# Decoder step on one core: the sample state of the scan updated by two wide VectorE operations a step in place of eight narrow ones

## The edit

`step` becomes one multiplication of the whole 128 x 1024 slot by the decays (one value for each partition and tile, broadcast along the 128 values), a wait for its completion, and one addition of all eight outer products from PSUM. The eight outer products are now signalled once a step, and ScalarE begins them when the step before has been added. `xb` keeps its size; its two halves are no longer used in turn.

```diff
             def outers(v):
                 g, k, _ = where(v)
                 act.wait_ge(on_rows, v + 1)
+                if v:
+                    act.wait_ge(stepped, v)
                 for n in range(HC):
-                    q = v * PAIRS + n // OUT
-                    if n % OUT == 0 and q >= 2:
-                        act.wait_ge(stepped, q - 1)
                     ch = (k % 2) * HC + n
-                    ins = act.activation(xb[:, q % 2, n % OUT, :], pbs[:, 0, n // (HC // G2)], ACT.Copy,
+                    ins = act.activation(xb[:, n // 4, n % 4, :], pbs[:, 0, n // (HC // G2)], ACT.Copy,
                                          scale=xdt_s[:, ch, g * 2 + k // 2:g * 2 + k // 2 + 1])
-                    if n % OUT == OUT - 1:
-                        ins.then_inc(outer, 1)
+                ins.then_inc(outer, 1)
...
                 dve.wait_ge(landed[v % TT], 16 * (v // TT + 1))
-                for n in range(HC):
-                    q = v * PAIRS + n // OUT
-                    if n % OUT == 0:
-                        dve.wait_ge(outer, q + 1)
-                    ch, col = (k % 2) * HC + n, g * 2 + k // 2
-                    ins = dve.scalar_tensor_tensor(out=ring[:, v % TT, n, :], in0=ring[:, v % TT, n, :],
-                                                   scalar=dxs[:, ch, 1, col:col + 1], in1=xb[:, q % 2, n % OUT, :],
-                                                   op0=ALU.mult, op1=ALU.add)
-                    if n % OUT == OUT - 1:
-                        ins.then_inc(stepped, 1)
+                ch0, col = (k % 2) * HC, g * 2 + k // 2
+                decay = dxs[:, ch0:ch0 + HC, 1, col:col + 1].broadcast_to([P, HC, STATE])
+                o(dve.tensor_tensor(ring[:, v % TT], ring[:, v % TT], decay, ALU.mult))
+                o.settle()
+                dve.wait_ge(outer, v + 1)
+                dve.tensor_tensor(ring[:, v % TT], ring[:, v % TT], xb[:].rearrange("p a b n -> p (a b) n"),
+                                  ALU.add).then_inc(stepped, 1)
```

More of the change, by code:

```diff
@@ L866, in scan @@
     AHEAD = 4
-    OUT = 2
-    PAIRS = HC // OUT
     BY_POOL = HPG // 2
@@ L1153, in step @@
                 dve.wait_ge(landed[v % TT], 16 * (v // TT + 1))
-                for n in range(HC):
-                    q = v * PAIRS + n // OUT
-                    if n % OUT == 0:
-                        dve.wait_ge(outer, q + 1)
-                    ch, col = (k % 2) * HC + n, g * 2 + k // 2
-                    ins = dve.scalar_tensor_tensor(out=ring[:, v % TT, n, :], in0=ring[:, v % TT, n, :],
-                                                   scalar=dxs[:, ch, 1, col:col + 1], in1=xb[:, q % 2, n % OUT, :],
-                                                   op0=ALU.mult, op1=ALU.add)
-                    if n % OUT == OUT - 1:
-                        ins.then_inc(stepped, 1)
+                ch0, col = (k % 2) * HC, g * 2 + k // 2
[5 more added lines that the diff above has]
+                                  ALU.add).then_inc(stepped, 1)
             def read_state(v):
                 g, k, _ = where(v)
-                dve.wait_ge(stepped, (v + 1) * PAIRS)
+                dve.wait_ge(stepped, v + 1)
                 per = HC // G2
```

## The computation

```python
xdt = xh * dt[..., None]
...
h = exp(dt * a)[..., None, None] * h0 + outer(xdt, bm)    # the state, written back
y = (h * cm).sum(-1)                                      # what it reads out
```

## Baseline

| | |
|---|---|
| median of 3 runs (lowest to highest) | 1723.47 us (1720.71 to 1723.5) |
| the profiled execution's own time | 1718.95 us |
| its span | 1717.1 us |
| busy over the span: PE, ScalarE (ACT), VectorE (DVE), POOL | 95%, 41%, 57%, 40% |

### Its profile

One profiled execution on the slowest core, in us unless ns is written; L12 is line 12 of the kernel. 1 busy time (PEld: TensorE's weight loads), 2 busy tenths in 40 slices (PEclk: granted clock), 3 DMA queues, 4 the chain that ended last, 5 costly groups with the idle time before them and its releaser, 6 DMA issues. The chain is left out here.

```text
span 1717.1 us, 33292 instructions
## 1 busy us (share of the span) xinstructions
PE 1622.7 (95%) x12936; PEld 1484.2 (86%) x12936; DVE 970.2 (57%) x1543; ACT 705.7 (41%) x1411; POOL 684.4 (40%) x376
## 2 busy tenths in 40 slices
PE   7999997887999999899999999999999999999999
PEld 7999995557999998456667999978899999999999
DVE  7667777997411562177764265532355688888100
ACT  5433337885412432155554334333323344344211
POOL 3334446984444333044443330021243334344343
PEclk9999998998999999989999999999999999999999
DMA  5222225543234454042004326436333232323233
GB/s 171 91 75 90 89 94 206 196 177 106 87 98 138 150 164 152 1 135 88 1 1 152 106 87 232 136 138 231 111 117 129 75 97 86 94 90 87 88 89 118
DMA packets 62848, 196.35 MB, mean 114 GB/s; under 512 B 7749, under 2 KB 20549, under 8 KB 59333
## 3 DMA queue, kind: packets, MB, share of 16 engines
q1 hardware_dynamic: 61588, 193.58, 34.2%
q10 hardware_dynamic: 1168, 1.53, 0.3%
HBM read 173.95 MB, written 22.14 MB: 114 GB/s over the span
## 5 line engine op out<-in xcount | busy, mean ns | idle before, releaser
L271 POOL TENSOR_TENSOR mm_ring<-mm_raw,mm_ring 128x1024 fp32r<-128x1024 f32 x153 | 376.7, 2463 | 686.2 <-ACT mm_ring L244 543.6
L244 ACT CAST mm_ring<-mm_raw 128x1024 fp32r<-128x1024 f32 x160 | 167.8, 1049 | 488.8 <-PE up_pp L283 230.3
L283 PE MATMUL up_pp<-h,mm_ring 128*128 128x260 f32 x2112 | 256.1, 284 | 2.6 <-DVE h L3151 2.0
L283 PEld LDWEIGHTS up_pp<-h,mm_ring 128*128 128x128 f32 x2112 | 255.5, 189 | 3.0 <-issue 3.0
L283 PE MATMUL ssd_pp<-h,ssd_ring 128*128 128x260 f32 x1680 | 205.4, 285 | 1.5 <-POOL ssd_ring L271 1.5
L283 PEld LDWEIGHTS ssd_pp<-h,ssd_ring 128*128 128x128 f32 x1680 | 204.7, 191 | 1.7 <-issue 1.7
L271 POOL TENSOR_TENSOR ssd_ring<-mixed,ssd_ring 128x1024 fp32r<-128x1024 f32 x40 | 98.5, 2463 | 146.4 <-ACT ssd_ring L244 138.6
L283 PE MATMUL up_pp<-act_t,mm_ring 128*128 128x260 f32 x1056 | 128.5, 284 | 2.6 <-POOL mm_ring L271 2.6
L283 PEld LDWEIGHTS up_pp<-act_t,mm_ring 128*128 128x128 f32 x1056 | 128.2, 190 | 2.8 <-issue 2.8
L283 PE MATMUL nq_pp<-h,mm_ring 128*128 128x260 f32 x960 | 119.9, 285 | 1.5 <-DVE nq_swapped L1472 1.5
L283 PEld LDWEIGHTS nq_pp<-h,mm_ring 128*128 128x128 f32 x960 | 117.1, 188 | 2.4 <-DVE nq_swapped L1472 1.7
(11 more groups left out here) (429 smaller groups left out, 2913.6 us busy)
## 6 DMA issues: line engine op xcount, KB each, us to landing
mm_raw<-in_w_up SPq DMA_DIRECT2D x44, 512.0 KB, 3.8
mixed<-in_w_ssd SPq DMA_DIRECT2D x40, 512.0 KB, 3.7
mem_ring<-in_mem_kv SPq DMA_DIRECT2D x16, 1024.0 KB, 6.3
mm_raw<-in_w_ssd_merge SPq DMA_DIRECT2D x24, 512.0 KB, 3.7
mm_raw<-in_w_mkv_qm SPq DMA_DIRECT2D x24, 512.0 KB, 3.8
mm_raw<-in_w_qk SPq DMA_DIRECT2D x20, 512.0 KB, 4.2
sc_seg<-cum_rows SPq DMA_DIRECT2D x16, 512.0 KB, 5.2
mixed<-in_ssd_state SPq DMA_DIRECT2D x16, 512.0 KB, 4.4
```

The source lines that it names most:

```text
L244: act.copy(self.ring[:, b % 2, 0], self.raw[:, b % 2]).then_inc(self.high, 1)
L271: pool.tensor_tensor(self.ring[:, u, 1], self.raw[:, u], self.ring[:, u, 0].bitcast(F32), ALU.subtract).then_inc(self.low, 1)
L283: last = pe.matmul(out(n), self.ring[:, b % 2, wn, k], x[:, xn, chunk + k, part], start=start and k == 0 and wn + xn == 0, stop=stop and k ...
```

## A guess before measuring

VectorE and GpSimd were taken as nearly full in a 7.7 us scan step; GpSimd's 7.33 + 1.2 us with gaps gives about 8.8 us, 18 us more over 16 steps, from 1723.47 to 1742 us, range 1731 to 1764.

## Timing with the edit

The kernel needs nearly the same time, 0.34% more.

The changed kernel takes 1725.68 us (median of 9 runs), the kernel before 1719.80 us (median of 9): a ratio of 1.0034, 95% interval 1.0019 to 1.0050. So it is slower, by about 6 us.

The account below looks back on a forecast made before the run.

Parts of the forecast that it names:

- VectorE gains nothing from fewer, wider operations: On VectorE in a scan step: two wide operations, 2.5 us, replace eight narrow ones with their waits, 2.7 us; about even.
- the two engines take turns: In the scan: VectorE's multiplication with two SBUF inputs and GpSimd's instructions do not run together; each waits for the other.
- The row that the prediction took for VectorE's side: Just after the scan: a 0.48 us VectorE operation took 2.62 us, ending as GpSimd's ended.
- the sum: GpSimd's step in the scan: 7.33 + 1.2 us, with gaps about 8.8 us, 1.1 us more, 18 us over 16 steps.
- 1.2 us shut out: GpSimd in each scan step: it stands still for the 1.2 us of VectorE's wide multiplication.
- 0.3 us of gaps: GpSimd in each scan step: some gaps on top of 7.33 + 1.2 us, making about 8.8 us.
- VectorE's wait: In each scan step: VectorE's multiplication waits for the GpSimd instruction under way, up to 2.36 us.

## Afterwards

### Why the prediction had the mechanism right and the size wrong

**The cause of the measured 6 us** is that the wide multiplication reads both inputs from SBUF and so waits for the GpSimd instruction under way. In the changed kernel this wait is 0.51 us of a step of 8.32 us, and the 16 multiplications together last 6.0 us longer than 16 unhindered ones of 1.22 us; the stage grew by 6.2 us. With a reduction of the same length and one SBUF input in its place, the wait was gone, the step was 7.81 us and the kernel took 1720.57 us, against 1718.23 us for the kernel before. With half of GpSimd's longest product left out, the unchanged multiplication met no GpSimd instruction in one step: it took 1.22 us and the step 7.82 us. In four kernels with waits from 0.31 to 0.82 us the step was always 7.81 us (7.87 us with one instruction more) plus the wait. The remaining 0.08 us a step, against 7.73 us before, is the exchange of eight narrow operations for two wide ones and its handshake with ScalarE.

**Nearly right: VectorE gains nothing from fewer, wider operations here.** The prediction put 2.5 us for the wide ones against 2.7 us for the narrow ones with their waits. Without a conflict the step was 7.81 us against 7.73 us, so it was no gain but 0.08 us of loss. A narrow operation did a multiplication and an addition in one pass over 128 values; the two wide ones pass over 1024 values twice. The Trainium skill, page "VectorE: DVE Perf Modes", section "The TRN2 errata — SBUF-src ops pay a fixed extra latency per instruction", gives (N + 151) / 0.96 ns for an fp32 addition of two tensors, which by that page would be an estimated 1.22 us for 1024 values. The trace agrees: the multiplication where it met nothing and the addition both took 1.22 us.

**Right: the two engines take turns.** The multiplication waited for GpSimd's instruction, and the next GpSimd instruction for the multiplication: the masking took 2.09 us where it took 1.10 us. The row that the prediction took for VectorE's side was of another kind, though: the operation that went from 0.48 to 2.62 us beside GpSimd just after the scan reads one tensor and a scalar column, not two tensors. An operation on two tensors, 5 us later in the same trace (427.73 us), bears the reading out: 2.91 us in place of 0.69 us.

**Wrong: the sum.** The prediction added up GpSimd alone: 7.33 us of its own work, 1.2 us shut out and about 0.3 us of gaps, 8.8 us a step, which is 1.1 us more for each of 16 steps. In the changed kernel GpSimd is indeed never idle, and its chain comes to 7.33 + 0.99 = 8.32 us. Three terms were mis-sized. GpSimd was held for 0.99 us, not 1.2 us. The 0.3 us of gaps, for which the prediction gave no row, were none. And not 16 steps paid but eleven: steps that begin a group leave out a GpSimd instruction of 1.04 us and lost only 0.3 us where nothing else held them up, and the run-in of the first two steps lost nothing (18.0 us after, 18.5 us before). Eleven steps of 0.59 us are 6.5 us, where 18 us were forecast. Besides, the forecast started from 1723.47 us, 3.7 us above the median of nine runs.

**Wrong: VectorE's wait had no term.** The prediction named it (up to 2.36 us) and then charged only the time for which GpSimd is shut out. With half of GpSimd's longest product left out, GpSimd was idle for 0.89 us a step, and still the step was 8.12 us and the kernel 0.34% slower than before. With a multiplication of half the size and a reduction for the rest, GpSimd was held half as long and idle for 0.42 us, but VectorE waited 0.37 us and the step was 8.24 us. With the same half multiplication moved 0.6 us later, to where GpSimd had just begun another instruction, the step was 8.69 us and the kernel 0.78% slower. Leaving half of the product out of the kernel before left its step at 7.73 us, so GpSimd did not set it: a held GpSimd costs little while it has idle time, but each moment that VectorE waits is lost. So of the wait of 0.51 us about 0.37 us stays with idle time on GpSimd. The other 0.14 us fits a GpSimd that has no idle time left to catch up in; no run shows that part by itself.

**Most of the price stood in the trace of the kernel before.** It has to be read from where in the step the new operation comes, not from totals. VectorE of the kernel before, where the sample state's update begins:

```profile
380.17 0.68 DVE L1193 TENSOR_TENSOR sc_state<-sc_state,sc_pst 128x512 f32<-128x512 f32 x1
380.76 1.12 DVE L1159 SCALAR_TENSOR_TENSOR mixed<-mixed,dxs,sc_xb 128x128 f32<-128x128 f32 x4
```

GpSimd of the kernel before at the same time:

```profile
378.91 2.36 POOL L999 TENSOR_TENSOR sc_m<-sc_seg,sc_br 128x1024 f32<-128x1024 f32 x1
381.23 1.09 POOL L957 TENSOR_SCALAR_AFFINE_SELECT sc_seg<-sc_seg 128x1024 f32<-128x1024 f32 x1
...
383.83 1.28 POOL L974 TENSOR_TENSOR zt<-zt,sc_yx 128x512 f32<-128x512 f32 x1 [0.36 <-DVE sc_yx L1181]
```

The update begins at 380.76 us, and the record of the GpSimd product under way ends at 381.27 us, 0.51 us later; in eleven of the 16 steps this distance is 0.50 to 0.53 us, since the two engines are tied to each other and meet at the same point. That it equals the measured wait is luck. In the four kernels with the multiplication the wait was 0.13 to 0.14 us shorter than this distance (0.51 us for 0.64 us in the changed kernel), so the trace before gives an estimated 0.38 us. In the changed kernel the distance is 0.13 us longer, which fits GpSimd coming later: it is held for 0.99 us and had 0.36 us to spare. Eleven steps of 0.38 us, with 0.08 us each for the wide form, are 5 us, against 6 us measured; the prediction used the range up to 2.36 us and the hold in its place.

**What stays open:** the 0.08 us a step between the narrow operations and the wide form without a conflict wasn't split into its parts (one more pass, the completion wait, the handshake once a step). The kernel with the reduction was 0.14%, or 2.3 us, above the kernel before; eleven steps of 0.08 us explain 0.9 us of it. In its trace the steps that begin a group, three of them at a lower granted clock (0.62 to 0.79), were another 1.5 us longer together than before. That is one traced execution; whether it explains the median is open.

### What to carry to other kernels

Before several VectorE operations are merged, look where the operands of the merged one lie: an operation with both inputs in SBUF takes turns with GpSimd, one with an input in PSUM did not here. One tensor in SBUF is no safe sign by itself: just after the scan an operation on one SBUF tensor and a scalar column (TENSOR_SCALAR) took 2.62 us beside GpSimd in place of 0.48 us. Price it from the timeline, as the rest of the GpSimd instruction that is under way where the operation comes; moving half the multiplication by 0.6 us changed a step by 0.45 us with the work the same. Time taken from an engine is a loss only beyond its idle time, so first find the engine that sets the step, and charge waits to that one.

### What the runs showed of the hardware

- A wait for the other engine lies inside the record. The multiplication read 1.73 us for 1.22 us of work, the masking 2.09 us for 1.10 us, and both engines looked busy: GpSimd 8.32 of 8.32 us.
- A wait ended a little before the other engine's record did, on both sides. VectorE waited 0.51 us where the GpSimd record had 0.64 us to go, and 0.82 us where it had 0.95 us. GpSimd was held 0.99 us where the multiplication's record had 1.15 us to go, and 0.45 us where one of half the size had 0.60 us.
- The narrow operations, which read one tensor and a scalar column from SBUF and the other tensor from PSUM, ran four in 1.12 us beside a busy GpSimd, and a reduction of one SBUF tensor kept its 1.21 us there. The Trainium skill, page "SBUF — State Buffer", section "Who interferes with whom", says that a VectorE reduction never contends; this trace agrees.
